# Row sums, final norm and state readout moved or re-shaped in a one-core decoder layer

**Trace summary.** The page is one execution under the profiler, slowest core; times in us unless marked ns, Lnnn a source line. Parts: engine busy times, 40 slices in busy tenths (PEclk is TensorE's granted clock), DMA queues, the critical chain, the costliest instruction groups (busy, mean ns, idle before and its releaser), DMA issues.

```text
span 1305.7 us, 24167 instructions
## 1 busy us (share of the span) xinstructions
PE 1262.5 (97%) x10107; PEld 1204.1 (92%) x10107; DVE 623.5 (48%) x833; ACT 425.6 (33%) x566; POOL 99.4 (8%) x100
## 2 busy tenths in 40 slices
PE   6999999999999999999879999999999999999996
PEld 5999999999999979998746999679999999999995
DVE  6444444443324618866886642445444444442222
ACT  5322222322222223356423422433534333332211
POOL 4000000000001000034451010100000000000000
PEclk8999999999999999999989999999999999999998
DMA  4323222332222212222545345712222222242201
GB/s 152 112 82 96 96 81 96 108 112 88 91 83 94 98 63 76 68 101 66 183 173 181 130 177 211 306 49 81 82 97 89 87 96 91 86 134 97 100 23 66
DMA packets 34338, 140.43 MB, mean 108 GB/s; under 512 B 4032, under 2 KB 4224, under 8 KB 31856
## 3 DMA queue, kind: packets, MB, share of 16 engines
q1 hardware_dynamic: 28512, 109.31, 24.9%
q0 software_dynamic: 5776, 30.41, 6.2%
HBM read 130.65 MB, written 9.06 MB: 107 GB/s over the span
## 4 chain that ended last, share of the span: by engine, by line
PE 92%; DVE 4%; issue 2%; ACT 2%; DMA 0%; DVEq 0%; SPq 0%; ACTq 0%
PE ps L414 28%; PE ps L416 28%; PE ps L415 27%; PE ps L1873 1%; PE ps L1811 1%; PE ps L1302 1%; DVE x_lo L553 1%; PE ps L532 1%; PE ps L1774 1%; DVE q_t L1452 1%; PE ps L1036 1%; PE ps L506 1%; PE ps L1965 0%; ACT w_hi L367 0%; DVE w_lo L377 0%
## 5 line engine op out<-in xcount | busy, mean ns | idle before, releaser
L414 PE MATMUL ps<-x_lo,w_hi 128*128 128x260 f32 (+1 forms) x1984 | 570.7, 288 | 17.4 <-DVE x_lo L553 11.3
L416 PE MATMUL ps<-x_hi,w_hi 128*128 128x260 f32 (+1 forms) x1984 | 563.8, 284 | 0.0
L415 PE MATMUL ps<-x_hi,w_lo 128*128 128x260 f32 (+1 forms) x1984 | 562.2, 283 | 0.0
L414 PEld LDWEIGHTS ps<-x_lo,w_hi 128*128 128x128 f32 x1984 | 376.7, 190 | 23.4 <-DVE w_lo L377 11.4
L415 PEld LDWEIGHTS ps<-x_hi,w_lo 128*128 128x128 f32 x1984 | 376.6, 190 | 2.0 <-issue 1.9
L416 PEld LDWEIGHTS ps<-x_hi,w_hi 128*128 128x128 f32 x1984 | 376.8, 190 | 0.0
L377 DVE TENSOR_TENSOR w_lo<-w_raw,w_hi 128x1024 fp32r<-128x1024 f32 (+1 forms) x188 | 248.0, 1319 | 107.4 <-ACT w_hi L367 100.9
L367 ACT ACTIVATE w_hi<-w_raw 128x1024 fp32r<-128x1024 f32 (+1 forms) x184 | 203.1, 1106 | 151.6 <-PE ps L416 119.2
L414 PE MATMUL ps<-gu_lo,w_hi 128*128 128x260 f32 x704 | 198.9, 283 | 0.0
L415 PE MATMUL ps<-gu_hi,w_lo 128*128 128x260 f32 x704 | 198.7, 282 | 0.0
L416 PE MATMUL ps<-gu_hi,w_hi 128*128 128x260 f32 x704 | 198.4, 282 | 0.0
(11 more groups left out here) (314 smaller groups left out, 1315.4 us busy)
## 6 DMA issues: line engine op xcount, KB each, us to landing
w_raw<-in_w_up SPq DMA_DIRECT2D x88, 512.0 KB, 3.4
w_raw<-in_w_down SPq DMA_DIRECT2D x32, 704.0 KB, 4.1
cache<-in_cache POOLq DMA_DIRECT2D x11, 1024.0 KB, 8.0
v_early<-in_cache POOLq DMA_DIRECT2D x5, 1024.0 KB, 8.4
w_raw<-in_w_qk SPq DMA_DIRECT2D x8, 512.0 KB, 3.5
w_raw<-in_w_xbc SPq DMA_DIRECT2D x8, 512.0 KB, 3.4
w_raw<-in_w_gz SPq DMA_DIRECT2D x8, 512.0 KB, 3.5
w_raw<-in_w_xk SPq DMA_DIRECT2D x8, 512.0 KB, 3.5
```

The source lines that it names most:

```text
L414: nc.tensor.matmul(out, w_h, m_l, start=start, stop=False)
L415: nc.tensor.matmul(out, w_l, m_h, start=False, stop=False)
L416: return nc.tensor.matmul(out, w_h, m_h, start=False, stop=stop)
```

**Old kernel.**

- median of 3 runs: 1307.49 us (1304.12 to 1308.12)
- profiled execution: 1307.49 us, span 1305.7 us
- TensorE busy: 1262.5 us, 97% of the span
- VectorE, ScalarE, GpSimd busy: 623.5, 425.6, 99.4 us
- mean granted TensorE clock: 0.987
- chain that ended last: TensorE 92%, VectorE 4%, issue 2%, ScalarE 2%
- one square of a 520-column tile (ScalarE): 0.62 to 0.64 us
- one add of a 520-column tile (VectorE, at the end): 0.70 us
- one 128x1024 weight split, high / low part: 1.06 / 1.21 us

**Task.**

```python
def rmsnorm(x, gain):
    y = xf * lax.rsqrt(jnp.mean(xf * xf, axis=-1, keepdims=True) + EPS)
    return y * gain
h = x + 0.5 * swiglu(rmsnorm(x, ffn1_norm), w1, w3, w2)      # 1024 -> 2816 -> 1024
u = rmsnorm(h, mix_norm)
...                                                          # projections, rotary, conv
r, ret_new = retention(q, k, v, state_ret)                   # 4 heads, state 128 x 128 of each sample
ys, ssm_new = ssd(x, dt, A, B, C, state_ssm)                 # 8 heads, state 128 x 64 of each sample
h = h + concat(gate(r), norm(ys)) @ w_out
h = h + cross_attention(rmsnorm(h, x_norm), mem)
h = h + 0.5 * swiglu(rmsnorm(h, ffn2_norm), w1, w3, w2)
y = rmsnorm(h, final_norm)
```

**Patch.** Five parts. The squares and row sums of the first norm come after the splits of x, on ScalarE and VectorE (before: between them, adds on GpSimd); the sums over the partitions are taken in the middle of unit 1 and spread after it (before: after unit 0, and in the middle of unit 1). For the first and the final norm a small Sqrt of a constant stands ahead of the wait for the row sums. Seven fp32 matmuls of zeros, 128x260, run on TensorE before the first tile. The readout places its weights, 32 columns wide, on four column groups, so that samples land in 4 x 32 rows instead of 8, and turns the 128 rows back; GpSimd clears the masks and VectorE copies into them. At the end the spread is made into two pairs of banks; VectorE makes six tiles straight from PSUM, ScalarE scales two by the gain, GpSimd multiplies them by the factor, and the tiles are stored one by one from two queues.

```diff
 RAW = 2
+Y_DVE = 6
+WARM = 7
 QUAD = 32
...
         v_part.close()
+        mask_part = ExitStack()
+        sb("under_masks", [P, 2 * DT * T - (HR + SG) * NS * QUAD], F32, mask_part)
+        q_mask = sb("q_mask", [P, HR, NS, QUAD], F32, mask_part)
+        c_mask = sb("c_mask", [P, SG, NS, QUAD], F32, mask_part)
+        mask_part.close()
         sb("hold_x", [P, 2 * DT * T], F32)
...
-        y_rows = cb[0:NS, 0, NS:T]
-        q_mask, c_mask = cb[:, 1, NS:NS + HR * NS * NS], cb[:, 1, NS + HR * NS * NS:NS + (HR + SG) * NS * NS]
+        x_rows, y_rows = cb[0:NS, 0, NS:T], cb[:, 1, NS:T]
         gn_inv, gn_inv_s = cb[0:HR, 2, NS:T], cb[0:HR, 3, NS:2 * NS]
         c_smp = cb[:, 3, 2 * NS:2 * NS + NS * NS + HR * HR]
-        own_column, pick_mean = c_smp[:, 0:NS * NS], c_smp[:, NS * NS:NS * NS + HR * HR]
+        pick_mean = c_smp[:, NS * NS:NS * NS + HR * HR]
         pick_h = flat(x_hi)[0:LOW + HR, DT * MEM:DT * MEM + HR * P].rearrange("p (h c) -> p h c", h=HR)
...
                                   (ready, ready0) if tile == 0 else None,
-                                  (lambda: norm_spread_pe(norm)) if norm and j == 1 else None).then_inc(unit_done, 1)
-                    if norm and j == 0:
+                                  (lambda: (norm_rows_pe(norm, inv_d) if norm == "ffn1" else norm_spread_pe(norm)))
+                                  if norm and j == 1 else None).then_inc(unit_done, 1)
+                    if norm and norm != "ffn1" and j == 0:
                         norm_rows_pe(norm, inv_d)
+                    if norm == "ffn1" and j == 1:
+                        norm_spread_pe(norm)
                     if after:
...
         def norm_add(name, n, i=None, eng=nc.vector):
+            if name == "ffn1" and n == 0:
+                eng.wait_ge(warmed, 1)
             w = NORM_COLS[name]
...
         def norm_rows_act(name):
             root, _, n = row_parts(name)
+            if name in ("ffn1", "final"):
+                spare = row_std[:, int(name == "final"), TOKT + MT:TOKT + MT + 1]
+                nc.scalar.activation(spare, eps, ACT.Sqrt)
             nc.scalar.wait_ge(rows_done, NORM_AT[name] + 1)
...
             mm.then_inc(spread_done, 1)
+        def final_spread_pe():
...
+            nc.tensor.wait_ge(diag_done, NORM_AT["final"] + 1)
+            for b in (4, 2):
+                for t in range(TOKT):
+                    at, n = (NS + t * CH, CH) if t < NCH else (0, NS)
+                    for a in range(2):
+                        lo, hi = max(at, a * HT), min(at + n, (a + 1) * HT)
+                        if lo < hi:
+                            mm = nc.tensor.matmul(ps[:, (b + a) * BANK + lo - a * HT:(b + a) * BANK + hi - a * HT], ones,
+                                                  diag[:, t, lo - at:hi - at], start=True, stop=True)
+                mm.then_inc(spread_done, 1)
...
+        def final_rstd_act():
...
+            for k in range(Y_DVE, DT):
+                nc.scalar.activation(y_out[:, k, :], h[:, k, :], ACT.Copy, scale=gain("final", k)).then_inc(y_gained, 1)
+            nc.scalar.wait_ge(spread_done, NORM_AT["final"] + 2)
+            nc.scalar.activation(two(rstd[:, :]), tile_halves(2), ACT.Copy).then_inc(rstd_done, 1)
...
         def norm_rstd_act(name, b=4):
...
         gu_done = sem("gu_done")
...
+        def warm_pe():
...
+            nc.tensor.wait_ge(sq_added, 1)
+            for _ in range(WARM):
+                mm = nc.tensor.matmul(bank(7, HT), sq_sum[:, 0:P], sq_sum[:, HT:T], start=True, stop=True)
+            mm.then_inc(warmed, 1)
         def ffn_pe(up, down, norm, f):
...
             if p < HR:
-                n, w, out = NS, P, bank(7, P, p * P, rows=NS)
-                mask = [q_mask[:, (p * NS + b) * NS:(p * NS + b + 1) * NS] for b in range(NS)]
+                w, at, steps, masks = P, p * P, 2, q_mask[:, p]
             else:
-                g, q = (p - HR) // 2, (p - HR) % 2
-                n, w, out = NS // 2, 4 * HP, bank(7, 4 * HP, g * 4 * HP, rows=NS)
-                mask = [c_mask[:, (g * NS + 4 * q + b) * NS:(g * NS + 4 * q + b + 1) * NS] for b in range(4)]
-            for b in range(n):
-                mm = nc.tensor.matmul(out, mask[b], state[:, BUFFER[p % 3], b * w:(b + 1) * w],
-                                      start=b == 0 and (p < HR or q == 0), stop=b == n - 1 and (p < HR or q == 1))
+                g, half = (p - HR) // 2, (p - HR) % 2
+                w, at, steps, masks = 4 * HP, g * 4 * HP, 1, c_mask[:, g, 4 * half:4 * half + 4]
+            for s in range(steps):
+                for j in range(4):
+                    b = 4 * s + j
+                    out = ps[QUAD * j:QUAD * (j + 1), 7 * BANK + at:7 * BANK + at + w]
+                    first, last = (s == 0, s == 1) if p < HR else (half == 0, half == 1)
+                    mm = nc.tensor.matmul(out, masks[:, b, :], state[:, BUFFER[p % 3], b * w:(b + 1) * w],
+                                          start=first, stop=last)
             mm.then_inc(y_done, 1)
         def masks_dve():
-            nc.vector.wait_ge(smp_loaded, 16)
+            nc.vector.wait_ge(masks_clear, 1)
             nc.vector.wait_ge(xc_done, 9)
             nc.vector.wait_ge(rot_done, 8)
-            column = own_column.rearrange("p (a b) -> p a b", a=NS).unsqueeze(1)
-            for out, source, n in ((q_mask, q_t[:, :, 0:NS], HR), (c_mask, cb[:, SG:2 * SG, 0:NS], SG)):
-                ins = nc.vector.tensor_tensor(out.rearrange("p (h a b) -> p h a b", h=n, a=NS),
-                                              source.unsqueeze(3).to_broadcast([P, n, NS, NS]),
-                                              column.to_broadcast([P, n, NS, NS]), ALU.mult)
+            for s in range(2):
+                own = slice(4 * s, 4 * s + 4)
+                nc.vector.tensor_copy(q_mask[:, :, own, s], q_t[:, :, own])
+                ins = nc.vector.tensor_copy(c_mask[:, :, own, s], cb[:, SG:2 * SG, own])
             ins.then_inc(masks_done, 1)
         def y_rows_act(n):
...
                 nc.scalar.wait_ge(y_back, 1)
-            nc.scalar.activation(y_rows, bank(7, rows=NS), ACT.Copy).then_inc(y_rows_done, 1)
+            nc.scalar.activation(y_rows, bank(7), ACT.Copy).then_inc(y_rows_done, 1)
         def y_back_pe(n):
...
             for i in range(4):
-                mm = nc.tensor.transpose(bank(6, NS, i * NS), y_rows[:, i * P:(i + 1) * P], ident[0:NS, 0:NS])
+                mm = nc.tensor.transpose(bank(6, P, i * P), y_rows[:, i * P:(i + 1) * P], ident)
             mm.then_inc(y_back, 1)
...
+        def of_samples(ap, n):
...
+            return ap.rearrange("p n (s j) -> p n s j", s=2) if n > 1 else ap.rearrange("p (s j) -> p s j", s=2)
...
+        def turned_rows(i=None):
...
+            rows = bank(6).rearrange("p (h j c) -> p h j c", h=HR, j=4)[:, :, :, 0:2]
+            return rows.rearrange("p h j s -> p h s j") if i is None else rows[:, i].rearrange("p j s -> p s j")
         def rs_r_act():
...
             nc.scalar.wait_ge(masks_done, 1)
-            nc.scalar.activation(q_t[:, :, 0:NS], v4(bank(6, HR * NS)), ACT.Copy).then_inc(rs_r, 1)
+            nc.scalar.activation(of_samples(q_t[:, :, 0:NS], HR), turned_rows(), ACT.Copy).then_inc(rs_r, 1)
         def sm_r_dve():
...
             for i in range(4):
-                ins = nc.vector.scalar_tensor_tensor(out=cx[:, i, 0:NS], in0=cx[:, i, 0:NS], scalar=d_skip[:, i:i + 1],
-                                                     in1=bank(6, NS, i * NS), op0=ALU.mult, op1=ALU.add)
+                part = of_samples(cx[:, i, 0:NS], 1)
+                ins = nc.vector.scalar_tensor_tensor(out=part, in0=part, scalar=d_skip[:, i:i + 1],
+                                                     in1=turned_rows(i), op0=ALU.mult, op1=ALU.add)
             ins.then_inc(sm_r, 1)
...
             load(1)
+            nc.gpsimd.wait_ge(unit_done, W_XK.u0)
+            nc.gpsimd.memset(q_mask[:, :, :, :], 0.0)
+            nc.gpsimd.memset(c_mask[:, :, :, :], 0.0).then_inc(masks_clear, 1)
             nc.gpsimd.wait_ge(ssd_s_done, NCH)
...
             nc.gpsimd.wait_ge(smp_lo_done, 1)
-            nc.gpsimd.wait_ge(unit_done, W_XK.u0)
             nc.gpsimd.memset(f32(inv_parts), 0.0).then_inc(pick_h_made, 1)
...
         def final_dve():
             norm_diag_dve("final")
-            nc.vector.wait_ge(rstd_done, NORM_AT["final"] + 1)
+            nc.vector.wait_ge(spread_done, NORM_AT["final"] + 1)
             nc.vector.wait_ge(unit_done, UNITS)
-            for k in range(DT):
-                nc.vector.scalar_tensor_tensor(out=y_out[:, k, :], in0=h[:, k, :], scalar=gain("final", k),
-                                               in1=rstd[:, :], op0=ALU.mult, op1=ALU.mult).then_inc(xf_done, 1)
+            for k in range(Y_DVE):
+                nc.vector.scalar_tensor_tensor(out=two(y_out[:, k, :]), in0=two(h[:, k, :]), scalar=gain("final", k),
```

(48 more changed lines are left out.)

**Effect.** New time over old: 0.9971, so close to no change.

The changed kernel takes 1302.52 us (median of 6 runs, 1300.03 to 1304.2) against 1306.62: ratio 0.9971, 95% interval 0.9957 to 0.9984. That is 4.1 us faster, by the interval 2.1 to 5.6. The profiled execution took 1303.69 us with a span of 1301.9.

The account below looks back on a forecast made before the run. TensorE, 97% busy, was taken to bound the kernel; first unit -4.7, readout -3 and end -0.3 us summed to -8.0, so 1299.5 us, range 1294.5 to 1303.

Parts of the forecast that it names:

- First unit: Start of the kernel: row sums off GpSimd, behind the splits, let unit 2 start near 26.7 us, not 31.9; -4.7 us.
- What was only named as a possibility: Behind unit 1's wait for the sums: the clock may drop for the rest of unit 1 and unit 2, 5.7 us more.
- the zero matmuls would not set the time: First unit: the zero matmuls raise the clock early, but the row sums then set the time; no size of its own.
- Readout: Readout matmuls: each piece saves about 1.4 us, only the last three count, 4.1 less about 1; -3 us.
- End: Final output tiles: six on VectorE save about 1.4 us; second spread, copy and GpSimd products take that back; -0.3 us.
- The early table load changed nothing here: End of the kernel: the table load was not on the path that sets the time; no saving counted.
- A tail of 2 us from GpSimd: End of the kernel, slower case: GpSimd's tail adds 2 us; one of the conditions for 1310 us.
- a readout that gives nothing: Readout, slower case: no saving there; one of the conditions for 1310 us.

**Why the prediction was partly right: the first unit carried it, two terms of the sum failed.**

The change made the kernel 4.1 us faster (1302.5 against 1306.6 us, ratio 0.9971, 0.9957 to 0.9984). The prediction was 1299.5 with a range of 1294.5 to 1303: the direction held, and the range by its upper end, but the saving was forecast at 8.0 us, about twice the measured one, and two of its three terms were wrong.

**Main cause.** The first norm's row sums, taken from GpSimd and put behind the splits of x. Put into the old kernel alone, together with the zero matmuls and the early table load, this made it 5.7 us faster by the medians (ratio 0.9957, 0.9945 to 0.9969), as much as the whole change or more. In the old trace four x_lo (the low part of a split tile of x) on VectorE took 6.90 us beside GpSimd's adds (13.92 us for eight, 1.74 each); with the adds on VectorE behind them eight take 5.45, and TensorE starts unit 2, the first weight tile that needs a freed PSUM pair, at 28.1 us instead of 31.9. The Trainium skill, page "SBUF — State Buffer", section "SBUF: two separate sides", says that a VectorE instruction with two SBUF inputs and a GpSimd instruction that reads SBUF want the same pair of ports, which the one that starts first holds whole while the other fully blocks. These traces agree: beside the adds an x_lo takes 1.73 us, the pace of one add, and 0.68 without them. No run moved the adds to the other engine without moving them behind the splits, so the two are not told apart in time.

**First unit: right in its mechanism; in the traces the term was 1.0 us too large.** It was put at -4.7 us, with unit 2 at 26.7 us; the pair of traces shows 3.7, with unit 2 1.4 us later than forecast. The chain was as forecast up to the sums: the last add ends at 20.3 (forecast 20.7), and TensorE waits 2.49 us for it in the middle of unit 1. What was only named as a possibility came true: behind that wait most of the rest of unit 1 ran at half clock, 0.42 us a matmul instead of 0.28, so that it ended at 25.0 (forecast 24.1) and the spread took 1.54 us (forecast 1.0). That is the 1.4 us. That the zero matmuls would not set the time was right: without them unit 2 started at 26.5, the time was 1301.4 us, which can't be told from 1302.5, and the clock stayed full; TensorE came later and waited 0.31 us. They buy a fast unit 0 whose result has to wait.

**Readout: this step failed.** It was put at -3 us, 1.4 for each of the last three pieces less about one (three times 1.4 is 4.2, where the prediction has 4.1), on the ground that VectorE and the weight splits set the pace only until 679 us, so that time saved on TensorE behind that is time won. The size of a piece was nearly right (0.64 us against 1.89, so 1.25 each), the place was not. With the readout put into the old kernel alone the time was 1306.97 against 1306.61 us, ratio 1.0003 (0.9994 to 1.0013): nothing. The traces show two things that stand against the saving. TensorE, idle 4.4 us ahead of the first unit of stage xv, the last stage with readouts between its weight units, ran that unit at half clock, 5.4 us against 3.0 at full; in the old trace it took 4.5, half clock for two thirds of it, so this adds 0.9 us to what was lost there before. And with this wait filled by idle matmuls, so that the unit took 3.0, the stretch up to the next stage was only 0.8 us shorter than with the same filler and the old readout, because the state updates and splits on VectorE and ScalarE and a weight transfer of 6.52 us came last in TensorE's place; the time stayed at 1306.7. The changed kernel's own chain of waits leaves TensorE in the same way, from 682.2 to 702.5 us. The old trace showed TensorE at the end of nearly every wait there, which said that it was last, and not by how little.

**End: this step failed, with its sign.** It was put at -0.3 us; the trace lost 2.3. VectorE's part came out as forecast: six tiles in 4.09 us instead of eight in 5.46. The last store landed 8.0 us after the first tile was begun, as before (8.1). The early table load changed nothing here, as forecast: the old trace had the load done at 1291.9 us, ahead of the row sums' end at 1292.7. A tail of 2 us from GpSimd was named only among the ways to end slower, like a readout that gives nothing, and neither was in the sum; both came true. GpSimd's closing DRAIN lasted until 1301.65 us, 3.8 behind its last product and 1.8 behind the last store's landing. With GpSimd out of the end and all eight tiles on VectorE, the span ended 0.4 us behind the last store and the kernel took 1299.7 us, 2.9 below the whole change. By the traces 1.9 of these belong to the two tiles that went by ScalarE and GpSimd. The other 1.0 is that the row-sum matmuls met half clock in the one trace (2.29 us) and not in the other (1.28), behind equal waits.

**What stays open.** Single traces of the runs differ by some 1.5 us in stretches that no edit touches, by where the half clock falls: from unit 2 to the first state update four of the eight traces took 602.1 to 602.2 us, the other four 603.6 to 603.7 (the kernel before and the whole change among these). In the four traces with the old first unit, unit 2 started between 31.2 and 33.9 us, in the three with the new one and the zeros between 28.1 and 28.3. So the 2.4 us that the pair of traces shows in the readout's stretch, and the difference between the 3.7 us of the first unit in the traces and the 5.7 of its timed run, are not put down to the edits. The granted clock differs between the kernels too: the median of the runs' means was 0.987 in the old kernel, 0.990 with the first-unit part alone and 0.984 with the readout alone. Why the one part should raise it and the other lower it stays open, and the one trace of the readout alone, of a run at 0.988, does not show where the others met half clock. GpSimd's closing drain was not tried by itself, with nothing else changed.

**What to carry to other kernels.**

Before a matmul group is made cheaper, ask what comes second in that stretch, and by how much: here a piece three times as fast gave nothing, since by the traces the state updates, the weight splits and a transfer were less than a microsecond behind. Keep GpSimd out of stretches in which VectorE sets the pace, and out of the last microseconds of a program: moving eight adds away from it, behind the splits, gave the gain, and two output tiles that ended on it cost about 1.9 us by the traces. Letting TensorE start sooner gained nothing here, as it then waited for the same sum.

**What the runs showed of the hardware.**

At the end of the program each engine has a closing DRAIN. VectorE's, issued at 1291.9 us with its last tiles, took 4.12 us and was over within 0.1 us of the last tile's end (1296.0). GpSimd's took 6.36 us from its issue and was over only 3.8 us after its last product. In the two traces shown whose kernels do not use GpSimd at the end it took 8.36 and 8.37 us, some 460 us before the end, where nobody waited for it; there GpSimd had last issued transfers.

The row sums of the last norm, behind the same 2.19 us of idle time, took 1.28 us in the kernel before and 2.29 in the kernel after: full clock in the one trace, half in the other. Runs of one and the same kernel differ too: of 23 runs of the kernel before, the three with a mean granted clock of 0.990 took 1303.6 to 1303.7 us, the seven with 0.986 took 1306.6 to 1308.5. The Trainium skill, page "TensorE: Matmul & The Clock Gate", section "Part 1: The HAM clock gate", says that the place of the change of clock varies from run to run of one kernel. These runs agree as far as the mean of a run can show it.
